# Squares of the norms ahead of both FFN up stages: summed on VectorE, then one matmul with ones

## The edit

For i = 0 and i = 2 the squares are now added on VectorE as they already are for i = 1: four adds (chunks 2-3 onto 0-1 after the first half of the squares; 6-7 onto 4-5, 4-5 onto 0-1, and 1 onto 0 after the second), then one matmul with ones for chunk 0.

```
-ADD_PRE = (((), tuple((c, 0, c // 4 + 1) for c in range(KC))),
-           (((0, 2, 2, 1), (4, 6, 2, 2), (0, 4, 2, 2), (0, 1, 1, 2)), ((0, 4, 2),)),
-           ((), tuple((c, 0, c // 4 + 1) for c in range(KC))))
+ADD_PRE = (ADD_EARLY, ADD_EARLY, ADD_EARLY)
```

```
-    "11pp11110p1110p0111011110ppp0pppppp0111111110aaaa1aaaa01qq1qqe1qqqqqqqqe01e1ccccccccccb1bbbbbbb01ge1eeqgg1g1gg0110dddddd"
...
+    "100000100011100001011110001111pp11110p1110p01110111110p111pp0pppppp0111111110aaaa1aaaa01qq1qqe1qqqqqqqqe01e1ccccccccccb1"
```

More of the change, by code:

```diff
@@ new lines @@
+    "p0a1a2a3a4b5e6b7e0e1e3b4a2a6q0f1f3b5f7f2a0a1e6b4e5e3e7b2b0b1c6c5f3f7f4f2c5c6g3g0d1g7g4d5d2d3c6c0h7h4h1h5070203g4g6g1g507"
+    "00020304c601c7d0d203d4d5h1h3h0h20607040501030002060704151113101215161701130400020506070103040002150607010304101512161711"
+    "131410150216171113141015121617111314000502061711131410151216171113140005020607010304000502160701030400050216171113141015"
+    "121607110314101512061711031400050602070103040006050211070300010406020507000311161412111705000612130401151017160213141115"
@@ new lines @@
+    "10171612131415010016071214131511101617021403050100020607040305p1000206071403050100a4a216171316a4a5q11710e3e614e5e2030605"
+    "12171310161415121117c3c016c412c511g7g3g612g01117131612101114151713060200010405070602030001140507161213101114151716120300"
+    "010405070602b300b1b4b50716d2d0f3d4f1f7f6d503h2a1a7a4h6h0h3a501e2e6e7e00302c1c607c2b0b4g5g1g6g7c305b1b2d3f6f7d005f4f6d1d2"
+    "13h7h4h0h615031701020400060507131102140016151712130011141615171002030104060507000213010406050700020301041605070002030104"
@@ new lines @@
+    "050710161213111410151716120301040015171612131114101517161213111410150706121311040005071612131114101517161213111400050706"
+    "020311040005070602030114001517161203111400150706030201040005070306021401000407050302060104001713151217111603040200150703"
+    "04011200161517131411121016051315171412110003060504070012p31611151417121006110504070200060103050417a2a7a0a1161315121613e0"
+    "e1e715e412q603100117151412c6c3c0c107b5b41216g0g1g7g3021610151117131412160005f11713f400b1b205d6f7f3d410d1d205070306041005"
@@ new lines @@
+    "h7h3h60102h0a417a513060102e0a4e706e3e0a50701c302000617c1c4c5021310g7g6b1b2g3g405171610f3f4b1d7f5b2d6f31410d1d21513171410"
+    "16h5h3010205h3h704000106120503040700010615120304170011161503141210171106030504020603050410171112160315040007010206030504"
+    "001701020603050410071112161310151417110216131015141711121613101514171112161300050407010216131015141711121613101514171112"
+    "060300050407010206031005040701020603001504171112160310150407110203060005040701030206050004011703060207050400111613121116"
@@ L76 @@
+    "150704020013010705041206101311171514121610131701151211140603060300060702030006071511121310161417051102030006040705010203"
+    "100604070501121316101417151211131610141715021103060004071512111316101417151211030600041715021113161014171512111316101417"
+    "150211131600040705120100030406070502110013141617"
 )
 ACT_ORDER = (
-    "ppppzppeaaqaaabaqaaaaqqabfbbbeaaaabbbbbbaaaaacbfbbgbccccbbbbdbcccccdhddd00c0000cc00c000000c0000ddddd0ccc0cc00dghdddddddd"
-    "d00001101111011111111111101001001100011111011111110011111100000000000000000001111110011001101101110011111011001001001100"
@@ L80 @@
[L80 to L83, removed]
+    "pppzpppeaaqaaabaqaaaaqqabfbbbeaaaabbbbbbaaaacabfbbgbccccbbbbdbcccccdhddd00c0000cc00c000000c0000ddddd0ccc0cc00dghdddddddd"
@@ new lines @@
+    "d00001101111011111111111101001001100011111011111110011111100000000000000000001111101011001101101110011111011001001001100"
+    "0000100011001000011000011001111111100000011111101111011001111110p10p0100pp011qq00101eaaaaa1010qqaaaaa111111cccc1cg11cccc"
+    "c11100000010111110000fb00bbbbhdbbb00bbdddaddd0a0adaa00aaa00edd00caaccgccc00bccccbbfb0b0dbbb1b1bdhddd111100ddddd000000000"
+    "000000011101011110111100011111111111111110000011101000001100101111100111111110110011111100011000000000000000011001101101"
@@ L84 @@
+    "1100111110111001001100000000100101001000000100100000000101010011p11p1101001101111111111111111pp01101100qq01e1a1aaa1aqqaa"
     "aaa0111g0c1ccccb1ccccc1101b1b0fbbbbbbb1d00h0ddd0dddddda10aaa0a0e0aaaaa10cgcc1ccccccbc001bbbfb1bbbbbd1hdd101000000d0dd00d"
-    "dd00d0010010000000000001110000110011101101100111100111111000111111111111010010011001001111111111111000111111110000011000"
+    "dd00d0010010000000000001110000110011101101001111100111111000111111111111010010011001001111111111111000111111110000011000"
@@ L86 @@
     "000000000000011001101101110011111011001100000011000010101000110000001000000000011101100011001100100111111111111111101101"
-    "001001100111111110001111110010111111111111100110000000000000000110011111111"
+    "001001100111111110001111110010111111111011110110000000000000000110011111111"
 )
 DVE_ORDER = (
-    "zzpppppppppaaaaaaaabbbbbbbbeaaaaaaaaqqqqqqqqebbbbbbbbeefccccccceceefffffefddddddddeeeffcfceffccccccggggggh0q00g0000ddddd"
-    "ddd00000000hhgggghhhhhh0hh0hg0001110110101000111111110001111111111100111111000000100011110000100001100000000010100100100"
@@ L92 @@
[L92 to L95, removed]
@@ L96 @@
-    "11pp11110p1110p0111011110ppp0pppppp0111111110aaaa1aaaa01qq1qqe1qqqqqqqqe01e1ccccccccccb1bbbbbbb01ge1eeqgg1g1gg0110dddddd"
-    "ddddff0ff0f1f00haaaaaaaahhh1hh00e0ccccc0ccccc0e1eeebbebbgbbbb1ggg1ddddddd1dddfggfff1ff110h00hhhhh00000001000011000000001"
-    "110100011101101010001111111100011111011111111100011111111000000000000010001100000000001001111001100001000000011011010001"
-    "110000110000110001111111111111101111110010101111111100111111110000000011111011101111011110111101110111011010100011111111"
@@ L100 @@
-    "00111111110001111100111111111000100000110011111111"
+    "zppzpppppppaaaaaaaabbbbbbbbeaaaaaaaaqqqqqqeqqbbbbbbbbeefccccccceceefffffefddddddddeeeffcfceffccccccggggggh0q00g00000dd00"
+    "0dddddd00000000hhgggghhhhhh0hh0hg000111011011010111001111111010011111111111001111110000001000111100001000011000000000101"
+    "0010010011110000001110000111000011000010000100011111111101111110011111111111111110000010001100000000110p10110p111pp00ppp"
+    "pppp011pp111q0111aa0aa10aqq1qaaae101qqqqqqqqe1e1e1ee1cccccc1ccq1g111gg1g10gg1000000111110000bb0bbbbbb1ddddddddfaaaaaaaaf"
@@ new lines @@
+    "ffffhe0cccccccchhhhheebbbbbbbbeee00gddddddddgfggggfffffh0000hhhhh0001011000010001110000000011100000111110111000001111111"
+    "100011111001111111110100111111100000000001000011000000000110111000011001001000011000011000011101000000101001011111011001"
+    "100000100011100001011110001111pp11110p1110p01110111110p111pp0pppppp0111111110aaaa1aaaa01qq1qqe1qqqqqqqqe01e1ccccccccccb1"
+    "bbbbbbb01ge1eeqgg1g1gg0110ddddddddddff0ff0f100hafaaaaaaahhh1hh00e0ccccc0ccccc0e1eeebbebbgbbbb1ggg1ddddddd1dddfggfff1ff11"
@@ L101 @@
+    "0h00hhhhh000000010000000000110000001110100011101101011011100111111110001111101111111110001111111100000000000001000110000"
+    "000000100111100110000100000001101101000110100011000011000111111111111110111111001010111111110001100011111100000000111110"
+    "11101111011110111101110111011010110111001111111100111111110001111100111111111000100000110011111111"
 )
```

## The computation

```
def _rmsnorm(x, w):
    xf = x.astype(jnp.float32)
    y = xf * lax.rsqrt(jnp.mean(xf * xf, axis=-1, keepdims=True) + EPS)
    return (y * w.astype(jnp.float32)).astype(x.dtype)

def _swiglu(x, wg, wu, wd):
    return (jax.nn.silu(x @ wg) * (x @ wu)) @ wd

def run_trunk(x, rg_conv_in, rg_h_in, sc_in):
    for i in range(DEPTH):              # layer 0: RG-LRU mixer, layer 1: short gated convolution
        ...
        x = x + _rmsnorm(m, norm_mix_post[i])
        f = _swiglu(_rmsnorm(x, norm_ffn_pre[i]), ffn_w_gate[i], ffn_w_up[i], ffn_w_down[i])
        x = x + _rmsnorm(f, norm_ffn_post[i])
```

## Where the time went without the edit

| | |
|---|---|
| time, median of 3 | 1502.16 us (1501.19 to 1512.46) |
| profiled execution | 1501.9 us; span of its slowest core 1500.3 us |
| PE / weight load / VectorE / ScalarE busy | 96% / 62% / 52% / 49% |
| matmuls | 9410, 1437.2 us busy |
| VectorE instructions | 1362, 775.7 us busy |
| chain that ended last | PE 86%, DMA 7%, VectorE 3%, ScalarE 3% |
| PE's longest waits in total | 16.6 us for ScalarE's squares, 14.5 us for weights |

### Its profile

One profiled execution on the slowest core, in us unless ns is written; L12 is line 12 of the kernel. 1 busy time (PEld: TensorE's weight loads), 2 busy tenths in 40 slices (PEclk: granted clock), 3 DMA queues, 4 the chain that ended last, 5 costly groups with the idle time before them and its releaser, 6 DMA issues.

```text
span 1500.3 us, 24019 instructions; the slowest of 8 cores (1491.6 to 1500.3 us)
## 1 busy us (share of the span) xinstructions
PE 1437.2 (96%) x9410; PEld 923.6 (62%) x9410; DVE 775.7 (52%) x1362; ACT 734.2 (49%) x1251; POOL 158.8 (11%) x304
## 2 busy tenths in 40 slices
PE   4878999999999999999999999999999999999996
PEld 1445666665666666666666566666666666666664
DVE  3887221576753576632077677783542127863203
ACT  3987312435662597521244576794551134453222
POOL 2011010101011001011010101010101100101100
PEclk9989999999999999999999999999999999999998
DMA  9899792949686629969382968566859836575912
GB/s 170 136 141 152 118 169 39 159 66 153 137 145 103 113 59 193 187 106 161 57 141 44 182 133 144 85 108 134 170 129 155 145 53 112 92 134 90 154 25 90
DMA packets 48498, 183.08 MB, mean 122 GB/s; under 512 B 5376, under 2 KB 5632, under 8 KB 47872
## 3 DMA queue, kind: packets, MB, share of 16 engines
q0 software_dynamic: 43200, 157.31, 64.4%
q1 hardware_dynamic: 5184, 24.22, 4.8%
HBM read 329.63 MB, written 9.17 MB: 226 GB/s over the span
## 4 chain that ended last, share of the span: by engine, by line
PE 86%; DMA 7%; DVE 3%; ACT 3%; issue 1%; POOL 0%; SPq 0%; DVEq 0%; POOLq 0%; ACTq 0%
PE PS L141 86%; DMA WR<-wts 4%; DMA Y<-xin 2%; ACT AR L141 1%; DVE AR L141 1%; DVE Y L141 1%; DVE X L141 1%; ACT L141 1%; ACT SQ L141 1%; ACT RSTD L141 0%; DMA X<-xin 0%; POOL WR L151 0%; DVE HNT L141 0%; ACT SIL L141 0%; DVE SQ L141 0%
## 5 line engine op out<-in xcount | busy, mean ns | idle before, releaser
L141 PE MATMUL PS<-HNT,WR 128*128 128x354 bf16 (+3 forms) x6144 | 952.0, 316 | 27.3 <-DMA WR<-wts 14.1
L141 PEld LDWEIGHTS PS<-HNT,WR 128*128 128x128 bf16 x6144 | 603.6, 98 | 362.2 <-issue 16.9
L141 PE MATMUL PS<-AR,WR 128*128 128x354 bf16 (+1 forms) x2304 | 358.1, 314 | 2.7 <-ACT AR L141 2.7
L141 DVE TENSOR_TENSOR AR<-SIL,PS 128x354 bf16<-128x354 f32 (+1 forms) x264 | 137.2, 522 | 353.9 <-PE PS L141 318.8
L141 PEld LDWEIGHTS PS<-AR,WR 128*128 128x128 bf16 x2304 | 225.4, 98 | 125.0 <-ACT AR L141 2.9
L151 POOL DMA_DIRECT2D WR<-wts x300 | 158.6, 531 | 1262.8 <-PE PS L141 1233.9
L141 ACT ACTIVATE SIL<-PS 128x354 f32<-128x354 f32 (+1 forms) x264 | 122.3, 466 | 340.9 <-PE PS L141 304.8
L141 ACT ACTIVATE SQ<-PS 128x354 bf16<-128x354 f32 (+1 forms) x192 | 90.5, 471 | 210.4 <-PE PS L141 197.2
L141 DVE TENSOR_TENSOR SQ<-SQ 128x708 bf16<-128x708 bf16 (+3 forms) x112 | 52.5, 471 | 143.5 <-ACT SQ L141 141.8
L141 PE MATMUL PS<-G,WR 128*128 128x354 bf16 (+1 forms) x768 | 122.1, 318 | 4.7 <-ACT AR L141 4.3
L141 ACT ACT_TABLE_LOAD x94 | 120.6, 1283 | 5.8 <-PE PS L141 2.4
(11 more groups left out here) (46 smaller groups left out, 426.7 us busy)
## 6 DMA issues: line engine op xcount, KB each, us to landing
WR<-wts POOLq DMA_DIRECT2D x300, 512.0 KB, 9.8
yout<-X SPq DMA_DIRECT2D x10, 712.0 KB, 11.4
Y<-xin SPq DMA_DIRECT2D x8, 712.0 KB, 9.9
HNT<-xin SPq DMA_DIRECT2D x4, 1424.0 KB, 14.0
X<-xin SPq DMA_DIRECT2D x4, 356.0 KB, 6.6
X<-xin SPq DMA_DIRECT2D x2, 712.0 KB, 14.0
yout<-X SPq DMA_DIRECT2D x4, 356.0 KB, 2.3
ostout<-OST SPq DMA_DIRECT2D x1, 408.0 KB, 2.9
```

Source lines behind the costliest of these rows:

```text
L141: ins = make(*args, **kw)
```

## Measured

Change in run time: +0.51%.

The changed kernel took 1510.52 us (median of 21 runs, 1507.39 at the lowest) where the kernel before took 1502.17 us: 1.0051 times as long, 95% interval 1.0037 to 1.0064. That is slower by half a per cent, inside the 1% that was given the best chance, but above the range of 1494 to 1506 us, and on the other side of the forecast of 2 us less. The ratios leave out the runs in which one die was disturbed; the medians do not.

The account below looks back on a forecast made before the run. PE, busy for 96% of the span, was taken as the bound. Kept gains of 6.5 us against costs of 1.4 and 3 us left about -2 us, so 1500 us was predicted, range 1494 to 1506 us.

Parts of the forecast that it names:

- the 1% that was given the best chance: Whole kernel: a time within 1% of before, chance 0.94; faster or slower by over 1% had 0.03 each.
- -6.5 + 1.4 + 3 us: Whole kernel: 6.5 us of kept gains, 1.4 us at norms where PE waits, 3 us at lead-ins; about -2 us.
- Seven matmuls saved per norm are worth 1.05 us to PE: At each of twelve norms, one matmul of 0.31 us replaces eight of 1.36 us; 12.6 us at most.
- Four or five more norms keep that gain, 5 to 6 us: Norms like that at 1111.43, where matmuls began later than about 1.4 us behind the square's end, keep PE's gain.
- Where the matmuls began 0.4 to 0.8 us behind the second square, 1 us is left in all: At four norms the new wait eats 0.6 to 1.0 of the 1.05 us gain, leaving about 1 us in all.
- The first group's norm costs 0.9 us, because PE already waits: At 108.64 us PE already waited for the square and half the matmuls ran inside earlier waits; adds cost 0.9 us.
- The second group's FFN 0 norm costs 0.5 us: At 600 us, taken as similar to the norm at 108.64 us, the adds cost 0.5 us.
- The writes of the third group's input end 1.8 us later: In the third group's lead-in, three adds delay writes PE awaits by about 1.8 us; two norms' gains are lost.
- The same place ahead of the second group costs 1 to 1.5 us: In the lead-in one group before the third group's, the same place may cost 1 to 1.5 us.
- The way to the other side that was named, late adds and newly dealt banks at every group boundary: Adds in VectorE's queue and new PSUM banks delay gate products and mixer inputs, 1507 us; no chance of its own.

## Afterwards

### Why the prediction was wrong

The main cause of the measured loss of 0.51%: of the twelve norms whose sum went from eight matmuls to four VectorE adds and one matmul, three stand where PE reached the sum before the squares were done, or where it was soon to wait for VectorE. With these three put back to eight matmuls, the kernel took 1499.98 us beside 1499.27 us, a ratio of 1.0009 (0.9998 to 1.0020). Between that kernel and the changed one the stretches of PE's timeline around the three differ by 1.85, 1.51 and 3.10 us, 6.46 us in all; by the two ratios it is 0.42%, 6.3 us. The largest of them is the norm ahead of FFN 1 of the second group's second tile: put into the old kernel alone, it made it slower by 0.30%, 1503.89 us beside 1499.49 us. Its three late adds stand between the first and the second of eight writes of the third group's first input, in the lead-in where the second group ends. PE's wait for these writes grew from 1.16 to 3.94 us, and behind it the granted clock fell to 0.50 and 80 matmuls took 13.91 instead of 12.24 us.

The step that failed is the sum of gains and costs, -6.5 + 1.4 + 3 us. Measured in the same terms, 1.9 us of gain was kept instead of 6.5; the two norms that PE reached before the squares were done cost 3.4 us instead of 1.4; the third group's lead-in, put down with 1.8 us and nothing for the clock, cost 4.05 us; and the second group's, put down with 1 to 1.5 us, cost nothing. That adds up to some 5.6 us more, where 0.51% is 7.7 us; the rest is not placed, as the stretches that hold waits for weights differ by over 1 us between executions.

- **Seven matmuls saved per norm are worth 1.05 us to PE: nearly right.** Where a norm has room, its stretch got shorter by 0.92 us (39.45 to 38.53 us in the third group). The one matmul began there 1.65 us behind the second square's end, 0.13 us later than the first of the eight had (1.52).
- **Four or five more norms keep that gain, 5 to 6 us: wrong.** In the old kernel the matmuls of five of the twelve began later than 1.4 us behind the square's end (1.52 to 5.66 us on the slowest core). Two of these kept 0.92 and 0.94 us. One, in the third lead-in, did get 0.93 us shorter (13.27 to 12.34), and gave it back in the wait that followed. The other two, in the first group ahead of FFN 0 and FFN 1 of the second tile, lie in stretches with weight transfers, and no gain can be read there. The sum itself was also at fault: its 5 to 6 us are about five full gains of 1.05, the third lead-in's among them, while the text said of that one that it is lost.
- **Where the matmuls began 0.4 to 0.8 us behind the second square, 1 us is left in all: missed, it is nothing.** There are five such norms, not four (0.38 to 0.79 us). The adds were sized at 1.4 us. In the changed kernel the square that began at 1315.41 ended at 1316.80, and the one matmul began at 1318.45: 1.65 us, with the hand-overs. The three stretches in the third group changed by -0.19, +0.20 and +0.06 us. The other two, in the lead-ins of the second and the third group, grew by 0.68 and 1.52 us, of which the new orders and banks alone brought 0.37 and 1.21.
- **The first group's norm costs 0.9 us, because PE already waits: right in kind, half of the size.** Its own stretch grew by 0.69 us (11.22 to 11.91), the next by another 1.16 (29.46 to 30.62). Two waits with matmuls between them, of 3.07 and 2.38 us, had become one of 7.81 us. The granted clock, which before was 0.50 from 110 to 112 us and 0.77 from 112 to 114, was now 0.50 from 112 to 116 us and 0.70 from 116 to 118.
- **The second group's FFN 0 norm costs 0.5 us: it cost 1.27 us (3.62 to 4.89), and 0.23 us more in the next stretch (18.55 to 18.78).** It is not like the first group's norm: in the old kernel PE did not stand still there, its eight matmuls ran in one go from 600.19 to 601.56 us beside a square that ended at 600.25. So the wait of 2.17 us for the adds is new. The adds also had to wait for their place in the queue. The timeline of the changed kernel:

```profile
599.27 1.39 ACT L139 ACTIVATE SQ<-X 128x1424 bf16<-128x1424 f32 x1
...
599.59 1.63 DVE L139 TENSOR_TENSOR Y<-Y,RSTD 128x1416 f32<-128x1416 f32 x1
...
601.14 1.47 DVE L139 TENSOR_TENSOR SQ<-SQ 128x712 bf16<-128x712 bf16 x3
...
602.75 0.31 PE L139 MATMUL PS<-SQ,ONES 128*128 128x356 bf16 x1 [2.17 <-DVE SQ L139]
```

  The square ends at 600.66, but the adds begin at 601.14 only, behind a long multiply of the other tile. So the one matmul began 2.09 us behind the square's end instead of 1.65: the queue is 0.44 us of it.
- **The writes of the third group's input end 1.8 us later: right.** From the second tile's norm ahead of the one in question to PE's first matmul on them it was 15.05 us (863.72 to 878.77) and is 16.90 (867.23 to 884.13), 1.85 us more. What the step left out, putting it at nothing, is the clock: 1.67 us on the next 80 matmuls, 0.9 us more on half of the cores. With 32 matmuls of no use issued in that wait, the clock stayed at 1.00 and the 80 took 12.24 us, so it is PE's standing still that costs it. The Trainium skill, "TensorE: Matmul & The Clock Gate", Part 1: The HAM clock gate, says that the array runs at 1.2 or 2.4 GHz and that an idle one falls back to the lower; the granted clock of 0.50 behind the 3.94 us agrees.
- **The same place ahead of the second group costs 1 to 1.5 us: not seen.** The whole lead-in took 49.52 us before and 49.50 us after, and 49.09 us with the new orders and the old sums.
- **The way to the other side that was named, late adds and newly dealt banks at every group boundary: half of it.** The adds cost time at one boundary only, and the new orders with the banks and the old sums took 1.0011 of before (1.0000 to 1.0022). The 0.95 us that the new orders cost in the third lead-in when that norm has its old sum come from ScalarE's order and not from the banks, as far as the trace shows: one activation stands behind the norm's Ln and Exp instead of ahead, VectorE is idle for it for 2.01 us, and PE waits for the writes behind. No run tested that by itself.

### What to carry to other kernels

A busy engine's share says little about where work can be taken off it: here 84 matmuls less on an engine that was 96% busy bought nothing, since the replacement is a chain of dependent adds that ends 1.65 us after its last input. Where PE reached the norm 1.5 us behind that input most of the gain was kept, at 0.4 to 0.8 us nothing was left, and where PE was there before the last square it cost time. Before moving work onto a half-idle engine, look at each place in its queue for what stands behind it there and who waits for that; three places of twelve cost 6.3 us by the ratios, and the other nine gave nothing clear of noise. Count a lengthened PE wait with the matmuls behind it, at both clock levels, and not by its own length alone.

### What was not expected of the hardware

A wait of 3.94 us on PE was followed by a granted clock of 0.50 and cost 13.91 instead of 12.24 us on the next 80 matmuls; one of 1.16 us at the same place cost none, and neither did one of 1.02 us followed by filler matmuls. The price differs between the cores of the changed kernel: from the norm's matmul to the next norm's it was 21.4 to 21.6 us on four cores and 22.3 to 22.7 us on the other four. On core 0, one of the latter, the 80 matmuls began at 881.59 us, and the clock was 0.54 from 880 to 884 us, 0.50 from 884 to 886 and 0.71 from 886 to 888; on the slowest core they began at 884.13, and it was 0.80, 0.50 and 0.84 in the three stretches from there. With the wait filled, it was 20.5 us on all eight.

A shorter wait can have the same price, and not in every execution. At the second group's FFN 0 norm PE waited 2.17 us for the adds. In the changed kernel the clock stayed at 1.00 behind it and the next 48 matmuls took 7.40 us; with only the third lead-in's norm put back, the same wait on the slowest core was followed by a clock of 0.71, then 0.50 (603 to 607 us), and the 48 took 9.08 us:

```profile
602.75 0.31 PE L139 MATMUL PS<-SQ,ONES 128*128 128x356 bf16 x1 [2.17 <-DVE SQ L139]
602.90 7.40 PE L139 MATMUL PS<-G,WR 128*128 128x356 bf16 x48
...
602.77 0.31 PE L144 MATMUL PS<-SQ,ONES 128*128 128x356 bf16 x1 [2.17 <-DVE SQ L144]
602.92 9.08 PE L144 MATMUL PS<-G,WR 128*128 128x356 bf16 x48
```

The stretch behind that norm was 18.8 us on all eight cores of the first, and 20.2 us on six and 18.8 us on two cores of the second.
